# Five expert weight units issued ahead of the output projection's last unit

**Trace summary.** How to read it: one execution, slowest core, us unless ns; L and a number is a source line. 1 busy time by engine, 2 the same in 40 slices (tenths; PEclk the granted TensorE clock), 3 DMA queues, 4 the chain that set the end, 5 groups by cost and what they waited for, 6 DMA issues and landing times.

```text
span 454.2 us, 7392 instructions
## 1 busy us (share of the span) xinstructions
PE 400.4 (88%) x2662; PEld 305.3 (67%) x2662; DVE 280.2 (62%) x381; ACT 245.9 (54%) x339; POOL 121.3 (27%) x177
## 2 busy tenths in 40 slices
PE   4999999999999899999998535999999999999800
PEld 3887887888877677778886534777777777776400
DVE  3526544344562697524301375799999999998655
ACT  4658213354523756521457730787878887878300
POOL 0362200160621130001337542122223222300641
PEclk9999999999999999999998955999999999999955
DMA  7966202222235320019921695799999999999658
GB/s 234 294 150 228 86 15 94 92 94 94 80 107 189 101 93 1 2 48 334 403 93 62 187 386 194 253 332 342 334 308 357 330 316 311 354 320 359 209 182 310
DMA packets 40636, 94.00 MB, mean 207 GB/s; under 512 B 12300, under 2 KB 12300, under 8 KB 40600
## 3 DMA queue, kind: packets, MB, share of 16 engines
q1 hardware_dynamic: 31528, 70.92, 46.0%
q0 software_dynamic: 5088, 16.06, 10.9%
q10 hardware_dynamic: 3984, 6.56, 4.0%
HBM read 81.27 MB, written 13.04 MB: 208 GB/s over the span
## 4 chain that ended last, share of the span: by engine, by line
PE 62%; DMA 7%; ACT 5%; issue 4%; DVE 2%; POOL 2%; ACTq 1%; POOLq 0%; SPq 0%; DVEq 0%
PE bank L1518 16%; PE bank L1520 15%; PE bank L1519 15%; PE bank L1703 2%; PE bank L1641 2%; PE bank L1842 2%; PE bank L1663 2%; ACT xn L938 2%; PE bank L1490 2%; DMA normed_tokens<-xn 2%; DMA raw<-in_w_up_dram 2%; DMA raw<-expert_rows,early_y 1%; PE bank L1545 1%; DMA xs<-normed_tokens,idx_cur 1%; DMA expert_rows<-yout 1%
## 5 line engine op out<-in xcount | busy, mean ns | idle before, releaser
L1390 DVE TENSOR_TENSOR wlo<-raw,whi 128x2048 fp32r<-128x2048 f32 x47 | 107.4, 2285 | 8.4 <-ACT whi L971 8.4
L1518 PE MATMUL bank<-whi,xT_hi 128*128 128x512 f32 x224 | 92.9, 415 | 1.0 <-DVE wlo L1069 1.0
L971 ACT ACTIVATE whi<-raw 128x2048 fp32r<-128x2048 f32 x45 | 86.0, 1912 | 4.5 <-DMA raw<-in_w_down_dram 3.3
L1520 PE MATMUL bank<-whi,xT_lo 128*128 128x512 f32 x224 | 88.4, 395 | 0.0
L1519 PE MATMUL bank<-wlo,xT_hi 128*128 128x512 f32 x224 | 88.3, 394 | 0.0
L1518 PE MATMUL bank<-whi,xsT_hi 128*96 128x512 f32 x128 | 52.5, 410 | 0.6 <-DVE xsT_lo L1396 0.5
L1520 PE MATMUL bank<-whi,xsT_lo 128*96 128x512 f32 x128 | 51.2, 400 | 0.0
L1519 PE MATMUL bank<-wlo,xsT_hi 128*96 128x512 f32 x128 | 51.1, 399 | 0.0
L1518 PEld LDWEIGHTS bank<-whi,xT_hi 128*128 128x128 f32 x224 | 42.6, 190 | 11.0 <-issue 3.2
L1520 PEld LDWEIGHTS bank<-whi,xT_lo 128*128 128x128 f32 x224 | 42.6, 190 | 9.5
L1519 PEld LDWEIGHTS bank<-wlo,xT_hi 128*128 128x128 f32 x224 | 42.8, 191 | 7.5
(11 more groups left out here) (208 smaller groups left out, 632.5 us busy)
## 6 DMA issues: line engine op xcount, KB each, us to landing
raw<-in_w_gate_dram SPq DMA_DIRECT2D x32, 512.0 KB, 5.5
raw<-in_w_up_dram SPq DMA_DIRECT2D x32, 512.0 KB, 7.5
raw<-in_w_down_dram SPq DMA_DIRECT2D x32, 512.0 KB, 6.9
raw<-in_w_in_dram SPq DMA_DIRECT2D x9, 1024.0 KB, 5.3
expert_rows<-yout POOLq DMA_DIRECT2D x16, 384.0 KB, 6.6
raw<-in_w_out_dram SPq DMA_DIRECT2D x4, 1024.0 KB, 5.0
x_sb<-in_x_prompt_dram SPq DMA_DIRECT2D x8, 256.0 KB, 6.1
normed_tokens<-xn ACTq DMA_DIRECT2D x4, 512.0 KB, 4.8
```

The source lines that it names most:

```text
L971: act.activation(whi[SPLIT_OF[m3]][:, :], eraw[slot][:, :], ACT.Copy).then_inc(m_hi, 1)
L1390: dve.tensor_tensor(wlo[SPLIT_OF[m3]][:, :], eraw[slot][:, :], whi[SPLIT_OF[m3]][:, :].bitcast(F32), ALU.subtract).then_inc(m_lo, 1)
L1518: pe.matmul(acc, x_hi, w_hi, start=start, stop=False)
L1520: return pe.matmul(acc, x_lo, w_hi, start=False, stop=stop)
```

**Old kernel.**

| what | value |
|---|---|
| median of three runs | 460.01 us (456.02 to 464.3) |
| profiled execution, its own time | 455.81 us |
| span in the trace | 454.2 us |
| TensorE (PE) busy | 400.4 us, 88% |
| VectorE (DVE) busy | 280.2 us, 62% |
| ScalarE (ACT) busy | 245.9 us, 54% |
| queue of SyncE's transfers | 70.92 MB, 46.0% of the DMA engines' span |

**Computes.**

```python
h = yp + jnp.concatenate([gm, sb], axis=-1) @ w_out[l]          # output projection, 1024 x 1024
yp = h + hier_moe(rmsnorm(h, norm2_g[l]), *moe_args)            # router, then 16 experts
...
hg = jnp.einsum('nd,edf->nef', xf, w_gate)
hu = jnp.einsum('nd,edf->nef', xf, w_up)
a = jax.nn.silu(hg) * hu * combine[:, :, None]
y = jnp.einsum('nef,efd->nd', a, w_down)
```

**Modification.** The loop that loaded units 12 and 13 now loads unit 12 alone. Unit 13 is issued later in the program: after expert units 0 to 4, just ahead of expert unit 5. Every wait stays as it was, each with its own load.

```diff
-            for n in range(2 * NB + 2, U_ALL):
-                load_unit(n)
+            load_unit(2 * NB + 2)
...
                     if isinstance(r, int) and isinstance(m, int) and m < NRAW:
                         if m < 6:
+                            if m == 5:
+                                load_unit(U_ALL - 1)
                             sp_.wait_ge(w_used, NU)
```

**Outcome.** The edit cost 2.3% of the run time.

The changed kernel took 470.55 us (median of five runs, 466.5 to 472.19) against 461.75 us for the kernel before (median of five, 456.02 to 464.34). The ratio is 1.0227, with a 95% interval of 1.0122 to 1.0331: the loss is clear of the noise, but whether it is more than 2% is not settled. All ratios leave out the slower ones of a kernel's runs, so they are not the quotients of the medians of all runs, which are given beside them (here 1.019). The profiled execution of after has a span of 468.9 us.

What follows compares the result with a forecast made beforehand. TensorE's output projection was taken to bound the stretch from 197 to 232 us, with weight transfers off the path. Nothing gained and 0.4 us of delay hidden in slack gave about zero: 460.0 us, range 456.0 to 464.0.

Steps and rivals of the forecast that it cites:

- Nothing gained from the early expert weights: Expert stage: units issued some 7 us sooner gain nothing, since ScalarE first reads them at 234.40 us, long after they landed.
- Both moments of issue: End of attention: SyncE issues expert units 0 to 4 from about 197.4 us, not 204.62; projection's last unit still near 204.
- The landing of the last unit near 216.6 us: Output projection: last unit behind 5 MB, 6.3 million bytes in 17.2 us plus start, lands near 216.6; ScalarE reads at 216.23.
- 2 us for the start: Start of the early transfers: an estimated 2 us pass until the first bytes move.
- The slack of 0.6 us: ScalarE's next copy ends at 218.76 us, TensorE wants it at 219.34: 0.6 us of delay free, hiding 0.4.
- The strongest way to slower: Early transfers run slower, last unit lands near 220 us, ScalarE held 3.7, TensorE 3.1, some clock lost: 464.5 us.

**Why the prediction was wrong.**

The prediction was no change, 460.0 us, with a range of 456.0 to 464.0; the kernel took 470.55 us, against 461.75 for the kernel before in the same set of runs. The main cause of the loss: the output projection's last weight unit, now queued behind five expert units, was read by ScalarE 3.3 us later than before, and TensorE needs ScalarE's next copy; TensorE stood for 2.46 us and then worked for some 7 us at a mean granted clock of 0.54. Putting only that wait into the kernel before, with no transfer moved, made it 1.0231 times as long (1.0073 to 1.0389), 6.2 us between the medians; the change, run beside it, gave 1.0189 (0.9959 to 1.0419), 6.0 us between the medians, and 1.0227 in the first set. Taking only that wait out of the changed kernel, by reading the unit later, brought it back to 462.07 us.

**Nothing gained from the early expert weights: right.** They were first read at 234.40 us before and had long landed. With all five issued early and the projection's last unit on ScalarE's queue, the kernel took 459.68 us, ratio 0.9996 (0.9922 to 1.007).

**Both moments of issue: right.** The prediction put the expert units some 7 us sooner and the last unit at the same moment as before. The first expert unit is issued with the end of attention, the last projection unit 6.69 us after it in both traces.

**The landing of the last unit near 216.6 us: this step failed.** The prediction counted the last unit and the five ahead of it, 6.3 million bytes, at 366 GB/s plus 2 us for the start, and put all other traffic at nothing. Counted from the end of attention, ScalarE read the unit at 22.16 us in the changed kernel, which is 219.5 on the clock of the trace before and 2.9 us later than predicted. In the 22.17 us from the first issue to that read the transfer engines moved 7.75 million bytes (349 GB/s), 1.4 million of them in two transfers that the sum left out. The view of the queues of that stretch tells them apart (packets, million bytes, share of the engines; `q1` is SyncE's queue, `q0` GpSimd's):

```profile
q1 hardware_dynamic: 2202, 7.18, 85.9%
q0 software_dynamic: 144, 0.52, 9.8%
```

SyncE's queue carried 0.89 million bytes more than the six units. They belong to loads issued behind the last unit, nearly all to expert unit 5, issued from 207.41 us on (the next unit only at 218.51), so a good part of unit 5 moved before the last unit had landed. GpSimd's 0.52 million are a norm vector that is spread over all partitions (128 x 1024 floats), released by the same end of attention. In the second trace of the changed kernel the two are 0.93 and 0.52 million.

```profile
POOL g2b L588 <- PE bank L1704: 33.1, 1, 33.1
```

This line of the view of waits, of the changed kernel, shows GpSimd's transfer of the norm vector released by attention's last matmuls (L1704), after a wait of 33.1 us.

From the unit's issue to its read, 15.47 us, the engines moved 404 GB/s; at that rate the 1.4 million bytes are 3.5 us. The other two terms of the sum nearly cancelled. The 2 us for the start stood on no row, and 3 us were lost there: the first 6.70 us, up to the unit's issue, moved 1.49 million bytes (223 GB/s), which would have taken 3.7 us at 404 GB/s. And 404 in place of 366 GB/s gave 1.6 us back on the counted bytes.

The place in the queue counts, and so do the bytes in flight beside it. The unit landed 4.9 us after its issue in the kernel before, 7.5 behind two expert units, 15.5 behind five, and 12.4 on a queue of its own beside them. Behind two there was no wait for it (460.81 us, ratio 1.0011); behind six, the read came 2.57 us later than behind five. The Trainium skill's page "DMA: Bandwidth & Descriptors", section "Queues, rings and completion order", says that each transfer engine takes the descriptors of one queue in their order and turns in rotation between queues; the trace agrees, since the same unit, issued at the same moment on ScalarE's queue, was read 3.1 us sooner. If each engine kept to the order, the 0.89 million bytes that overtook the unit mean that some engines were further along than others; that is not shown here.

**The slack of 0.6 us: right.** The prediction took it from the gap between the end of ScalarE's next copy and TensorE's use of it. A read that came 0.2 us late, in the kernel with the unit on ScalarE's queue, left TensorE without a pause. A read 3.29 us late (22.16 against 18.87) put the router matmuls 2.63 us back.

**The strongest way to slower came in its effect, for another reason, and was priced too low.** The prediction named a landing near 220 us, with ScalarE held for 3.7 us, TensorE for 3.1 and some clock lost, and gave it 464.5 us; all ways to be over 2% slower had a chance of 0.03. The reason it gave, a lower rate of the early transfers, is not what made the unit late: 349 GB/s over the whole stretch, its start included, against the 366 counted makes 0.8 us on 6.3 million bytes, less than the 2 us that the sum already held for the start. The effect was nearly as named, 3.29 us for ScalarE and 2.63 for TensorE. The clock was mis-sized: 1.4 us were left for it, and the stretch from the first group of router matmuls to the second took 7.38 us at a granted clock of 0.54 where it had taken 4.13 at 1.00, that is 3.25 us more. In the second trace of the changed kernel it was 1.68 us more (5.81 at 0.71). The Trainium skill's page "TensorE: Matmul & The Clock Gate", section "Part 1: The HAM clock gate", says that the full rate of 2.4 GHz is earned by activity and that an idle engine falls back to half of it; the trace agrees, with matmuls of 512 columns starting 0.43 us apart behind the pause and 0.23 us apart ahead of it.

**What stays open.** The stage from the end of attention to the first read of expert weights is longer by 5.90 us in one trace of the changed kernel, by 4.19 in another and by 6.19 with the wait alone; the medians of all runs are longer by 8.8, 6.0 and 6.2 us. So the stage's growth matches the loss with the wait alone, and 2 to 3 us of the changed kernel's loss stay unexplained, where the runs of one kernel spread over 6 to 11 us. The next stage, of the router, took 0.8 to 1.7 us more than before in the traces with a pause, but also 0.8 more in one without. The expert stage is shortest in the two traces with no transfer moved (175.5 and 176.6 us) and runs from 177.6 to 182.3 us in the six with units moved ahead. That would fit a price of the early transfers, but the times show none: with five units early and no pause the medians were 459.68 and 462.07 us, and with two 460.81, against 461.71 for the kernel before. The ratio of 1.006 (1.0003 to 1.0116) with the unit read later leaves room for a small one, which was not separated.

**What to carry to other kernels.**

Before a prefetch is put ahead of a load in a queue, add up all that is in flight from the first issue to the load's landing, on all queues and also what is issued just behind it, and compare with the moment of first use; here 0.6 us of slack were no margin for 1.4 million bytes left out of the sum. A late load is paid by everything behind it on the engine that waits in program order: moving ScalarE's read of the unit two row tiles later took the time from 470.55 to 462.07 us with the transfers untouched. Price a pause of TensorE with the slow clock behind it: in the four traces with a late read it cost 1.7 to 3.6 us, beside 2.5 to 5.2 us by which the first router matmuls started late.

**What the runs showed of the hardware that was not expected.**

Pauses of 2.33, 2.46, 3.23 and 5.04 us in otherwise unbroken matmuls were all followed by the low clock, at a mean granted clock of 0.71, 0.54, 0.58 and 0.51, and the same work behind them took 5.81, 7.38, 6.92 and 7.70 us against 4.13. The price does not follow the length of the pause: 2.33 and 2.46 us differ by 1.57 us behind it.

Even a pause of 1.1 us can be followed by it, or not. In the router stage TensorE stands for 1.10 to 1.15 us ahead of one group of router matmuls in every trace. In the kernel before, the work up to the next group then took 5.80 us at a granted clock of 0.71 (243.98 to 249.78 us); in the first trace of the changed kernel, 4.61 us at 1.00 (252.26 to 256.87 us). The second trace of the changed kernel went as the kernel before.

A 1 MB transfer on a second queue, beside what was left of six units on the first, landed 12.4 us after its issue, where an even share of 366 GB/s between the two queues would have taken 5.7 us (1.05 million bytes at 183 GB/s). In that time, with the engines at 407 GB/s, the first queue moved 3.80 million bytes in 1037 packets and the second 1.05 million in 528, so the unit had a third of their packets but a fifth of their bytes; whether its smaller packets were the reason was not tested.

And one transfer's issue on SyncE took 3.25 us (at 207.41 us in the trace after; 3.12 us for the same issue in the second trace) where those around it took 0.33 to 1.05, with the transfer engines at a busy share of 0.96 from 199.70 to 221.87 us.
